# A trunk kernel whose expert dot products read the normed tile from PSUM, with GpSimd's gather requests written out

## The edit

The normed tile of each half is copied by ScalarE into two PSUM banks (`h_psum`), once per layer and tile, and the dot product takes its second operand from there. Since that occupies four banks, the key scores of the heads use two banks instead of four, and wait for the choice two heads earlier instead of four. GpSimd's loop over the groups is written out with constant wait values and addresses. The copy of a group's indices moves from ahead of the group's first request to just behind the last u request of the group before.

```diff
@@ -151,7 +151,9 @@
         hid = sb("hid", 2 * GROUP)
         gel = sb("gel", 2 * GROUP)
         act_w = sb("act_w", 2 * GROUP)
-        bank = [ctx.enter_context(nc.psum_tensor(f"bank{i}", [P, 512], F32)) for i in range(8)]
+        pair = [ctx.enter_context(nc.psum_tensor(f"pair{i}", [P, 1024], F32)) for i in range(4)]
+        bank = [pair[i // 2][:, (i % 2) * 512:(i % 2 + 1) * 512] for i in range(8)]
+        h_psum = [pair[3], pair[2]]
 
         x3 = cut(x_sb, 0, T, D)
         mod6 = cut(mod, 0, 6, D)
@@ -278,6 +280,7 @@
         wexp_in, wexp_exp, choice_ready = map(lsem, ("wexp_in", "wexp_exp", "choice_ready"))
         idx_ready, u_used, v_used, gel_ready, act_ready, diag_ready, y_ready = map(lsem, (
             "idx_ready", "u_used", "v_used", "gel_ready", "act_ready", "diag_ready", "y_ready"))
+        h_copied = lsem("h_copied")
         turns = {e: lsem(f"turns_{e}") for e in ("pool", "dve")}
 
         def chunk_wait(eng, i):
@@ -500,43 +503,38 @@
                         select(h_, ALU.is_ge, 0.0, 0, [[-2 * b, n], [0, b]], 1)
                         select(h_, ALU.is_ge, 0.0, b - 1, [[2 * b, n], [0, b]], -1)
                     pool.sem_inc(masks_set, 1)
-                    def gather(table, ring, landed, used, b, k, n):
-
-                        gate(pool, "pool", used, n + 1)
-                        at = idx_cur[:, b * GROUP + k:b * GROUP + k + 1]
+                    def gather(table, ring, landed, used, g, k):
+
+                        pool.wait_ge(used, GROUP * g + k + 1)
+                        at = (g % NIDX) * GROUP + k
                         pool.indirect_dma_start(ring[:, k, :], None, table,
-                                                bass.IndirectOffsetOnAxis(ap=at, axis=0)).then_inc(landed[k], 16)
-
-                    def fetch_indices(b, g):
-
-                        gate(pool, "pool", choice_ready, g + 1)
-                        pool.tensor_copy(idx_cur[:, b * GROUP:(b + 1) * GROUP],
-                                         idx_all[:, bass.ds(g * GROUP, GROUP)]).then_inc(idx_ready, 1)
-                        gate(pool, "pool", idx_ready, g + 1)
-
-                    for g in range(2):
-                        fetch_indices(g, g)
+                                                bass.IndirectOffsetOnAxis(ap=idx_cur[:, at:at + 1], axis=0))\
+                            .then_inc(landed[k], 16)
+
+                    def copy_indices(g):
+
+                        pool.wait_ge(choice_ready, g + 1)
+                        if g >= NIDX:
+                            pool.wait_ge(v_used, GROUP * (g - NIDX + 1) + RING)
+                        at = (g % NIDX) * GROUP
+                        pool.tensor_copy(idx_cur[:, at:at + GROUP], idx_all[:, g * GROUP:(g + 1) * GROUP])\
+                            .then_inc(idx_ready, 1)
+
+                    copy_indices(0)
+                    for g in range(NG):
+                        pool.wait_ge(idx_ready, g + 1)
                         for k in range(GROUP):
                             if g == 0 and k == 4:
 
                                 pool.wait_ge(streamed, B_PEER + 2)
-                                pool.sem_inc(turns["pool"], 1)
-                            gather(u_rows, u_ring, u_landed, u_used, g, k, g * GROUP + k)
+                            gather(u_rows, u_ring, u_landed, u_used, g, k)
+
+                            if k == GROUP - 1 and g < NG - 1:
+                                copy_indices(g + 1)
                             if g:
-                                gather(v_rows, v_ring, v_landed, v_used, 0, k, k)
-                    with pool.Fori(0, (NG - 2) // NIDX) as i:
-                        for m in range(NIDX):
-                            g = NIDX * i + (2 + m)
-                            b = (2 + m) % NIDX
-
-                            gate(pool, "pool", v_used, GROUP * (g - NIDX + 1) + RING)
-                            fetch_indices(b, g)
-                            for k in range(GROUP):
-                                gather(u_rows, u_ring, u_landed, u_used, b, k, GROUP * g + k)
-                                gather(v_rows, v_ring, v_landed, v_used, (b + NIDX - 1) % NIDX, k,
-                                       GROUP * (g - 1) + k)
+                                gather(v_rows, v_ring, v_landed, v_used, g - 1, k)
                     for k in range(GROUP):
-                        gather(v_rows, v_ring, v_landed, v_used, (NG - 1) % NIDX, k, GROUP * (NG - 1) + k)
+                        gather(v_rows, v_ring, v_landed, v_used, NG - 1, k)
 
 
                 @block.scalar
@@ -786,7 +784,11 @@
                                            scale=act_w[:, b * GROUP + k:b * GROUP + k + 1])\
                                .then_inc(diag_ready, 1)
 
+                    def h_copy(t):
+                        act.activation(h_psum[t][:, :], tok3[:, t, :], ACT.Copy).then_inc(h_copied, 1)
+
                     query_copy(0)
+                    h_copy(0)
                     query_copy(1)
                     exponentials(1, slice(0, TOPK))
                     query_copy(2)
@@ -796,6 +798,7 @@
                             exponentials(chosen_at(0, h + 1), slice((h + 1) * TOPK, (h + 2) * TOPK))
                         else:
                             exponentials(T * PEER_HEADS, slice(PEER_HEADS * TOPK, T * PEER_HEADS * TOPK))
+                            h_copy(1)
                         experts(2 * h + 1, 1)
                         if h < PEER_HEADS - 3:
                             query_copy(h + 3)
@@ -1174,7 +1177,7 @@
                         for half in range(2):
                             at = (2 * t + half) * P
                             ins = pick(topv[:, t, half, h, :], topi[:, t, half, h, :],
-                                       bank[1 if first else 4 + h % 4][:, at:at + P], left[:, half, :])
+                                       bank[1 if first else 4 + h % 2][:, at:at + P], left[:, half, :])
                             if half:
                                 ins.then_inc(picked, 1)
                             else:
@@ -1217,10 +1220,12 @@
 
                     def experts(g, b, t):
 
+                        if isinstance(g, int) and g % TG == 0:
+                            dve.wait_ge(h_copied, t + 1)
                         for k in range(GROUP):
                             dve.wait_ge(u_landed[k], 16 * (NG * l + g + 1))
                             row = u_ring[:, k, :]
-                            dve.tensor_tensor_reduce(out=row, in0=row, in1=tok3[:, t, :], scale=1.0, scalar=0.0,
+                            dve.tensor_tensor_reduce(out=row, in0=row, in1=h_psum[t][:, :], scale=1.0, scalar=0.0,
                                                      op0=ALU.mult, op1=ALU.add,
                                                      accum_out=hid[:, b * GROUP + k:b * GROUP + k + 1])\
                                .then_inc(u_used, 1)
@@ -1700,11 +1705,11 @@
 
                     def key_scores(h):
                         pe.wait_ge(q_ready, h + 1)
-                        if h >= 4:
-
-                            pe.wait_ge(picked, chosen_at(1, h - 4))
+                        if h >= 2:
+
+                            pe.wait_ge(picked, chosen_at(1, h - 2))
                         for t in range(1 if h == 0 else 0, T):
-                            ins = score_products(h, t, 4 + h % 4)
+                            ins = score_products(h, t, 4 + h % 2)
                         ins.then_inc(keys_scored, 1)
```

## The program it belongs to

```python
def chunk(hc):                                   # 128 tokens
    q = (hc @ wq).reshape(PEER_CHUNK, PEER_HEADS, PEER_QDIM)
    s1 = jnp.einsum('chd,nd->chn', q[..., :half], k1).astype(jnp.float32)
    s2 = jnp.einsum('chd,nd->chn', q[..., half:], k2).astype(jnp.float32)
    v1, i1 = lax.top_k(s1, PEER_TOPK)
    v2, i2 = lax.top_k(s2, PEER_TOPK)
    ...
    gw = jax.nn.softmax(sc, axis=-1)
    hid = jnp.einsum('chkd,cd->chk', u[e], hc).astype(jnp.float32)
    act = (jax.nn.gelu(hid, approximate=False) * gw).astype(hc.dtype)
    return jnp.einsum('chk,chkd->cd', act, v[e])
```

## Baseline

| quantity | value |
|---|---|
| median of 3 runs | 2230.96 us |
| the profiled execution's own time | 2232.37 us |
| span of the profiled execution | 2230.6 us |
| TensorE matmul busy | 1727.7 us (77%) |
| VectorE busy | 1325.4 us (59%) |
| GpSimd busy | 1171.4 us (53%) |
| ScalarE busy | 445.0 us (20%) |
| software DMA queue (the gathers) | 536.94 MB, 65.1% of 16 engines' span |
| u dot products, L1223 | 512, mean 1224 ns |
| gather requests, L507: u / v | 512 / 512, mean 1071 / 1126 ns |
| request's issue to landing, median | 6.2 us |

### Its profile

The page is one execution under the profiler, slowest core; times in us unless marked ns, Lnnn a source line. Parts: engine busy times, 40 slices in busy tenths (PEclk is TensorE's granted clock), DMA queues, the critical chain, the costliest instruction groups (busy, mean ns, idle before and its releaser), DMA issues. The chain is left out here.

```text
span 2230.6 us, 20941 instructions
## 1 busy us (share of the span) xinstructions
PE 1727.7 (77%) x5841; PEld 917.8 (41%) x5841; DVE 1325.4 (59%) x3030; ACT 445.0 (20%) x1028; POOL 1171.4 (53%) x1196
## 2 busy tenths in 40 slices
PE   5999986788776677667779999868887666776776
PEld 3887654344322222222248876534433222222222
DVE  4945558788885444444359555577788754444443
ACT  1132231212122111111111332211222211111111
POOL 2000005777777777777520000067777777777774
PEclk9978998999999999999979799989999999999999
DMA  8650237999999999999887402479999999999997
GB/s 307 241 197 1 76 109 265 336 364 355 346 365 345 348 390 371 352 360 367 299 318 252 156 1 79 151 266 358 351 349 361 361 349 355 365 367 364 366 364 272
DMA packets 210027, 646.66 MB, mean 290 GB/s; under 512 B 19012, under 2 KB 30624, under 8 KB 209952
## 3 DMA queue, kind: packets, MB, share of 16 engines
q0 software_dynamic: 147456, 536.94, 65.1%
q1 hardware_dynamic: 62496, 108.78, 13.9%
HBM read 644.59 MB, written 1.05 MB: 289 GB/s over the span
## 5 line engine op out<-in xcount | busy, mean ns | idle before, releaser
L1716 PE MATMUL bank<-scratch,nsa 128*128 128x512 f32 x2048 | 1017.4, 627 | 409.9 <-DMA scratch<-in_peer_v_dram,idx_cur 349.9
L1223 DVE CUSTOM_DVE_ANT_0 scratch<-scratch,tok 128x1024 f32<-128x1024 f32 x512 | 616.4, 1224 | 501.1 <-DMA scratch<-in_peer_u_dram,idx_cur 497.3
L1716 PEld LDWEIGHTS bank<-scratch,nsa 128*128 128x128 f32 x2048 | 364.6, 195 | 1053.5 <-issue 506.6
L507 POOL DMA_INDIRECT scratch<-in_peer_v_dram,idx_cur x512 | 576.5, 1126 | 156.1 <-issue 135.1
L507 POOL DMA_INDIRECT scratch<-in_peer_u_dram,idx_cur x512 | 548.2, 1071 | 208.3 <-issue 116.0
L785 ACT ACTIVATE nsa<-ident,act_w 128x128 f32<-128x128 f32 x512 | 205.4, 401 | 1081.8 <-PE bank L1716 1054.5
L513 POOL COPY idx_cur<-idx_all 128x8 int32 (+1 forms) x64 | 20.3, 317 | 647.1 <-DVEq L1206 646.8
L1323 PE MATMUL bank<-hT,wring 128*128 128x256 f32 x640 | 144.1, 388 | 0.2 <-DMA wring<-in_w_in_dram 0.2
L1323 PEld LDWEIGHTS bank<-hT,wring 128*128 128x128 f32 x640 | 124.7, 195 | 18.9 <-issue 1.0
L1293 PE MATMUL bank<-wring,cT 128*128 128x512 f32 x72 | 40.5, 697 | 30.2 <-DMA wring<-in_ada_w_dram 30.2
L1665 PE MATMUL bank<-wring,mixT 128*128 128x512 f32 x128 | 56.3, 595 | 5.4 <-DVE mixT L1122 3.7
(11 more groups left out here) (314 smaller groups left out, 1574.6 us busy)
## 6 DMA issues: line engine op xcount, KB each, us to landing
wring<-in_ada_w_dram SPq DMA_DIRECT2D x24, 1024.0 KB, 7.4
scratch<-in_ada_w_dram SPq DMA_DIRECT2D x24, 1024.0 KB, 10.6
wring<-in_w_in_dram SPq DMA_DIRECT2D x20, 1024.0 KB, 7.3
wring<-in_w_out_dram SPq DMA_DIRECT2D x8, 1024.0 KB, 6.2
wring<-in_peer_wq_dram SPq DMA_DIRECT2D x8, 1024.0 KB, 6.3
scratch<-in_peer_u_dram,idx_cur POOLq DMA_INDIRECT x512, 6.2
scratch<-in_peer_v_dram,idx_cur POOLq DMA_INDIRECT x512, 6.2
scratch<-in_peer_wq_dram SPq DMA_DIRECT2D x4, 1024.0 KB, 7.1
```

Of the source, the lines that this page charges most:

```text
L507: pool.indirect_dma_start(ring[:, k, :], None, table, bass.IndirectOffsetOnAxis(ap=at, axis=0)).then_inc(landed[k], 16)
L1223: dve.tensor_tensor_reduce(out=row, in0=row, in1=tok3[:, t, :], scale=1.0, scalar=0.0, op0=ALU.mult, op1=ALU.add, accum_out=hid[:, b * GRO ...
L1716: ins = mm(bank[2 * t + c][:, :], diag[k % 2], v_ring[:, k, c * 512:(c + 1) * 512], start=False, stop=False, skip_group_check=True)
```

## Timing with the edit

Faster: a run takes 7.7% less time than it did.

The changed kernel takes 2056.84 us (median of 4 runs, 2055.73 to 2059.55) against 2226.49 us before (4 runs, 2220.34 to 2239.04): a ratio of 0.9233, 95% interval 0.9188 to 0.9278, or 170 us less. The profiled execution took 2057.48 us, its span is 2055.8 us.

A forecast was written before the change was run, and what follows sets the result against it. The prediction took GpSimd as pacer before and the DMA engines at 374 GB/s as the bound after: at most 55 us less, 35 counted, less a few microseconds of small costs, giving 2196 us, 8 in 10 between 2150 and 2226.

The forecast's parts named there:

- who set the pace: Two expert stages: GpSimd, writing requests 76 of each 100 us, sets the pace, just under the transfers' ceiling.
- requests of 0.94 + 0.30 us: GpSimd's requests: with the dot product reading PSUM, all take about 1.24 us, gap included.
- the size of what was left: Expert stages' transfers: only the step from about 360 to 374 GB/s remains to gain; 35 us counted.
- at most 55 us less: Expert stages' transfers: 537 MB take 1436 us instead of 1491 at the higher rate.
- the ceiling: DMA engines in the expert stages: 0.97 to 0.99 busy, limited to 374 GB/s, about 1.40 us a request.
- GpSimd's gain of some 0.2 us a request: GpSimd in the expert stages: its own gain is mostly lost in waits for row buffers.
- the first groups: First groups of each layer, DMA 0.92 busy: they still wait for their choices, so 35 us is counted, not 55.
- the index copy: GpSimd, per group: the copy costs up to 1.0 us, which copying one group ahead removes.
- the small costs: ScalarE's two copies per layer and the scores with two banks: a few microseconds at most.
- The feared stall of TensorE at the scores: Scores: waiting for the choice two heads earlier, some 2 us in twelve heads, leaves 2255 us; slower by over 1%: 0.05.

## Review

### Why the prediction was half right

**The main cause.** Before, GpSimd could not write requests fast enough: one per 1.45 us, above all since a request that started inside a dot product with two SBUF operands waited for its end (1.99 us instead of 0.94). From 480 to 930 us what the held ones took beyond 0.94 us adds up to 42 us beside dot products, or 0.14 us for each of 310 requests. With the second operand in PSUM no dot product holds a request: most take 0.94 us with 0.30 us between two, which is faster than the transfers can follow, and those run at 409 to 410 GB/s, 1.28 us a request, the best rate that any of these kernels kept up. The operand, with the copies and score banks that it needs, made 2223.77 us into 2067.04 by itself (0.9275); with everything else of the change kept and the operand alone put back into SBUF the kernel took 2146.10 us, 89 more than the changed one, and the long requests were back. Slowing GpSimd to 1.49 us a request by a memset, with the PSUM operand left in place, gave all of the gain back (2258.39 us, one run). The Trainium skill, SBUF — State Buffer, section "SBUF: two separate sides", describes an exclusive lock between VectorE and GpSimd, also for a VectorE operation with two SBUF inputs against a GpSimd operation that reads SBUF: whichever starts first keeps it for its whole instruction, and the other is fully blocked. The trace agrees for the requests, which read their indices from SBUF: one that began 0.04 us behind a 1.22 us dot product took 1.99 us. It does not show the other direction: a dot product that began 0.15 us behind a request took 1.23 us as usual, and none of the 512 before took more than 1.3 us.

**Right: who set the pace.** The prediction read from the waits that GpSimd never waited long for a row buffer and so set the pace, and from the timeline that dot products held it. It expected requests of 0.94 + 0.30 us, and they came so, but for the few (7 of 357) that VectorE's other work with two SBUF operands still holds.

**Wrong: the size of what was left.** The prediction's term was 537 MB at 374 GB/s instead of 360, "at most 55 us less", of which it counted 35; the kernel gained 170. The step that failed was the ceiling. It took the DMA share of 0.97 to 0.99 for nearness to the limit, and 374 GB/s, the best of its windows of 50 and 100 us, for the limit. The transfers reach 410: 537 MB then take 1310 us instead of 1491 at 360 GB/s, an estimate of 181 us less, near the 170 measured. Two steps that hung on this ceiling fell with it. GpSimd's gain of some 0.2 us a request was to be mostly lost in waits for row buffers; over the whole kernel these waits rose only from 61 to 89 us. And the first groups, for which the prediction kept back 20 us since they would wait for their choices, went from 333 to 409 GB/s (380 to 430 us).

A shorter window of the kernel before shows that 374 was no limit (us; busy us of PE, PEld, DVE, ACT, POOL; clock, DMA share, GB/s):

```profile
777.00:806.00 29.00, 20.19 (x42) 7.15 (x43) 12.76 (x23) 4.23 (x11) 21.73 (x23) 1.00 1.01 398
```

Here hardly a request was held, and the transfers followed at 398 GB/s. The share cannot show this distance. With GpSimd slowed it was 0.96 at 351 GB/s, and unhindered 1.03 at 410, since in these runs a packet took longer when requests came slower: the software queue's packets filled 65.1% of the span of 2230.6 us before, that is 1452 us on each engine, and 65.9% of 2055.8 us after, 1355 us, for the same 536.94 MB. The Trainium skill, Perfetto Trace Analysis, section "Identifying the Most-Contended Engine", calls the occupancy of 16 DMA engines misleading; these runs agree, with 0.96 at 351 GB/s.

The rest of the profile before gave no sign of a limit either: nothing piled up in the 16 row buffers, GpSimd's longest wait for one was 1.0 us in most of the second stage, and a request landed 6.2 us after its issue. After the change that is 10.4 us. What sets the ceiling at 410 GB/s, no run shows.

**Partly right: the index copy.** The prediction gave the 1.0 us per group to the copy's place. Put back ahead of its group, in the written-out loop, the copy cost 0.27 us of wait and the kernel kept its time (2055.64 us). The 0.97 us came with the old loop; with the old loop and the copy's old place back, and the PSUM operand kept, the kernel was some 10 us slower. With the SBUF operand left in, the written-out loop and all the rest together took the kernel to 2146.10 us, 78 us less than before. The two gains do not add up (157 and 78 against 170), which fits a ceiling of the transfers that cuts off what is over.

**Right: the small costs.** ScalarE's copy to PSUM takes 1.02 us, four times in all. Dot products are no faster. The feared stall of TensorE at the scores did not show: its matmuls there waited 2.3 us in all, for ScalarE, in both kernels, and never for VectorE's choice.

### What to carry to other kernels

Where GpSimd writes the requests and hardly waits for a buffer, it is the pacer, however full the DMA rows look; compare GB/s with the best rate that any variant of the kernel, or any short stretch of it, reaches, and look at the time from issue to landing: that it grew (6.2 to 10.4 us) showed here that requests queue up, though a short one alone does not show that the transfers have room (6.6 us at 409 GB/s, below). Look in the timeline for GpSimd instructions that start inside a VectorE one and run long; here, putting one of VectorE's two SBUF operands into PSUM freed them at no cost to VectorE (1219 ns against 1224), and once the transfers were the limit further work on GpSimd brought little (some 10 us).

### What the hardware showed beyond that

The cost of the hold hangs on phase. In the kernel with the SBUF operand put back and the loop written out, GpSimd was hardly held late in the second stage; its timeline there:

```profile
2001.12 1.23 DVE L1228 CUSTOM_DVE_ANT_0 scratch<-scratch,tok 128x1024 f32<-128x1024 f32 x1 [1.33 <-DMA scratch<-in_peer_u_dram,idx_cur]
...
2002.14 1.01 POOL L510 DMA_INDIRECT scratch<-in_peer_u_dram,idx_cur  x1 [0.31 <-issue]
...
2003.52 0.96 POOL L510 DMA_INDIRECT scratch<-in_peer_v_dram,idx_cur  x1 [0.16 <-issue]
2003.67 1.23 DVE L1228 CUSTOM_DVE_ANT_0 scratch<-scratch,tok 128x1024 f32<-128x1024 f32 x1 [1.32 <-DMA scratch<-in_peer_u_dram,idx_cur]
```

A v request starts 0.15 us ahead of a dot product and is not held; the u request starts near a dot product's end and is held for some 0.07 us. A held request, long or short, ends some 0.8 us after the VectorE instruction that held it. Rows land every 2.56 us, the dot product follows a landing, and so the order repeats at 409 GB/s. A request lands 6.6 us after its issue there, so the rate of the ceiling can be kept without the long queue of the changed kernel.

In the kernel before, the same order held from about 777 to 812 us, at 398 GB/s until 806. An index copy with its 1.0 us of idle time shifted it at 791 us without losing it; after the next one, at 812 us, it was lost, and at 822.78 a request took 1.97 us again. From 430 to 1100 and 1500 to 2200 us the rate stayed between 341 and 375 GB/s in windows of 50 to 100 us. Whether it would have settled without these breaks was not tried. In the kernel with the SBUF operand put back and the loop written out, the profiled execution ran at about 360 GB/s early in each stage and at 385 to 409 late. So it lost less than the 120 us that such holds would cost over all 1024 requests (an estimate, 1.40 us a request against 1.28): 107 us in that execution against the changed kernel's profiled one, 89 in the median. Why most of the executions were faster than the profiled one, no trace shows.

The Trainium skill, HBM Reference, section "Specifications (TRN2)", puts a core's share of the memory's bandwidth at about 358 GB/s, and about 425 for a core that streams alone. Here one core alone moved 409 to 410 GB/s through gathers of 4 KB rows; that the kernel before stood at 359 was GpSimd's pace, and only looked like that share.
